# One layer of a hybrid decoder on eight cores: x ahead of the indexer weights, own tokens scaled out of PSUM, and a split last output half

## The chip, the cores and the metric

The kernel runs as one program on all eight NeuronCores of a Trainium2 chip. A core has TensorE (matmuls, written into PSUM), VectorE, ScalarE and GpSimd (elementwise work), SyncE (which issues most transfers) and 16 DMA engines. The engines run their own instruction lists side by side and wait for one another on semaphores. In the profile they are PE (PEld for its weight loads), DVE, ACT, POOL and SP. The time of a run is that of the slowest of the eight cores, in microseconds (us) on the device.

## The reference

The layer takes a sequence x of 1024 tokens of width 1024 and one conditioning vector c. Cut to what matters here:

```
shift, scale, gate = split(W_ada silu(c) + b_ada)
h = rmsnorm(x) * (1 + scale) + shift
cb, cc, cx, cz, q, k, v, az, qi, ki, wi = split(h @ W_in)
conv  = cb * causal_conv3(cc * cx)
score = sum over 8 heads of wi * relu(qi . layernorm(ki))      # indexer
attn  = softmax over the 256 best keys of (q . k / 8 - slope * distance) @ v
y = group_rmsnorm(concat(conv, attn)) * g * silu(concat(cz, az))
out = rmsnorm(x + gate * (y @ W_out)) * final_gain
```

All of it is float32. The indexer's selection must be the reference's, so the products ahead of it are made in parts: an operand is split into a high part, rounded to the matmul's fast format, and a low part that holds the rest, and three products (high by high, high by low, low by high) are summed.

## The kernel before

Each core computes the output of 128 tokens (its own) and, for that, the keys and values of all 1024. x arrives transposed and rolled, so that the own tokens are the last 128 of the 1024 columns; with two more ahead of them for the convolution they are 130. The model width of 1024 is cut into eight slices of 128 (`kt`). There is no planner: the lists of the engines are written out by hand, one function per engine, and their order is the schedule.

**Load stage.** SyncE issues the loads in one list (`load_ada`, `load_x`, `load`, lines 372 to 427): the constants, the indexer weights `w_ki`, then in turn a slab of W_ada, a slice of x and slabs of W_in, 512 KB each. Weight slabs go through a ring of five slots; a slab's slot is loaded again when its last user is done (`w_used`). For each slice VectorE multiplies a slab of W_ada by silu(c) and sums (`modulate`, line 823), which gives 1 + scale of that slice. ScalarE makes the high part of x by that scale (`scaled_high`, line 573), VectorE the low part (`scaled_low`, line 835). TensorE then does, per slice, four matmuls for the indexer key (`index_key`, lines 1138 and 1139) and six for each of the key slabs `k0` and `k1` (`first_keys`, which calls `keys`, lines 1125 to 1128). `k1` starts with slice 1, where slice 0 is caught up. ScalarE makes the high part of every weight slab (`slab_high`, line 577), GpSimd the low part (`slab_low`, line 476). Squares of x are summed on ScalarE and VectorE, and at slice 6 TensorE sums them over the partitions (line 1163) and spreads the reciprocal roots into the two halves of the PSUM tile `ps_m` (line 1172).

**Root and own tokens.** ScalarE copies the roots from `ps_m` to `r_all` (line 606). VectorE runs `shift(0)` to `shift(7)`, the `modulate` of the other half of W_ada; between `shift(3)` and the rest stand the product of the own 130 columns of x with their roots (line 897, signalled by `own_scaled`), the scaling of the indexer key (901) and of `k1` (`keys_scaled`, 866), and `own_halves_low(0)` (887). Shifts 4 to 7 read silu(c) from a PSUM bank that ScalarE fills (643). `keys_low(1)` (871) follows shift 5. ScalarE applies scale and shift to the own tokens (`own_shifted`, 619). TensorE waits for `r_copied`, fills in the first products of `k2` (`keys_parts`), then waits for the own tokens' low part and for `keys_low(1)` and projects the indexer queries (`project_slab`, 1189 to 1191). Then come the shift's part of the indexer key (1225), its centring (1233) and normalisation (`z_k`, 920), its transposes (1246), and the scores of eight heads (1283, 1284), the first of them into `ps_p`. A search by bits over the scores, the values, the gates, the convolution and the attention follow.

**End.** `project_out` (1397) multiplies y by W_out slab by slab into two halves of 512 columns in `ps_p`; the last two slabs go half by half. For each half VectorE multiplies by the gate (1096) and adds x (1097), ScalarE sums the squares (796). Then VectorE multiplies by the final gain (1103), ScalarE takes the root (799), VectorE scales both halves (1108), and SyncE stores each (445).

## Time and profile before

| what | us |
|---|---|
| three runs | 246.5, 264.65, 265.6 (median 264.65) |
| the profiled execution | 246.29 |
| its span on core 7, the slowest | 244.5 |
| its spans on the other seven cores | 238.9 to 241.6 |
| TensorE busy on core 7 | 216.1 (88%) |
| VectorE | 188.7 (77%) |
| ScalarE | 120.1 (49%) |
| GpSimd | 100.7 (41%) |

The span of a core runs from its first to its last instruction; the time of the execution is a little longer. A busy share is an average over stages that differ, so it says little of what an edit in one stage is worth: the timeline of that stage says it. "Idle before" in a row is how long the engine had stood still ahead of that instruction, with what ended it. Consecutive matmuls overlap in the records, so their distance counts and not their length.

### The profile page before, as it was taken

The page shows a single profiled execution, that of the slowest core. Times are in us where ns is not written, and L with a number is a line of the kernel's source. Part 1 is how long each engine was busy: PE and PEld are TensorE (multiplying, and loading weights), DVE is VectorE, ACT ScalarE, POOL GpSimd, SP SyncE. Part 2 cuts the span into 40 slices and gives each one's busy share as a digit, 9 for nine tenths or more (in the row PEclk, how much of TensorE's full clock was granted, in tenths as well). Part 3 has the DMA queues.
Part 4 walks back from the last instruction along what each step waited for, and adds up shares of the span by engine and source line. Part 5 has one row for each costly group of instructions (what it writes and reads, how often), then busy time and mean ns, then how long its engine had stood idle before and what let it go on. Part 6 is the DMA issues. An engine that isn't in the chain of part 4 may idle for free.

```text
span 244.5 us, 3054 instructions; the slowest of 8 cores (238.9 to 244.5 us)
## 1 busy us (share of the span) xinstructions
PE 216.1 (88%) x1083; PEld 169.8 (69%) x1083; DVE 188.7 (77%) x335; ACT 120.1 (49%) x172; POOL 100.7 (41%) x118
## 2 busy tenths in 40 slices
PE   3069998991997979999999999999999999999990
PEld 2048876881796848888888847876788998996430
DVE  1279999799575589999999999999974537998025
ACT  6383476349575699239351034154306454675101
POOL 7663000033650765995947331999120344100000
PEclk9999999999799999999999999999999999999997
DMA  6999999999652000191182736466359844100002
GB/s 118 286 345 294 292 337 334 348 340 310 230 180 78 0 0 3 8 346 74 8 337 78 267 109 238 149 194 208 135 154 310 317 169 124 52 0 1 0 0 86
DMA packets 12595, 41.94 MB, mean 172 GB/s; under 512 B 1442, under 2 KB 1442, under 8 KB 12580
## 3 DMA queue, kind: packets, MB, share of 16 engines
q1 hardware_dynamic: 12580, 41.75, 52.2%
q8 instruction: 8, 0.13, 0.2%
q14 instruction: 7, 0.06, 0.1%
HBM read 41.22 MB, written 0.52 MB: 171 GB/s over the span
## 4 chain that ended last, share of the span: by engine, by line
PE 73%; DMA 8%; DVE 8%; issue 4%; SPq 4%; ACT 2%; DVEq 0%
PE ps_l L1269 13%; DMA x_in<-xt 8%; PE ps_p L1356 6%; PE ps_p L1397 6%; PE ps_m L1387 5%; PE ps_m L1269 4%; PE ps_m L1312 3%; PE ps_l L1200 3%; PE ps_p L1189 3%; PE ps_p L1190 2%; PE ps_p L1191 2%; PE ps_l L1125 2%; PE ps_l L1126 2%; PE ps_l L1128 2%; SPq L391 2%
## 5 line engine op out<-in xcount | busy, mean ns | idle before, releaser
L476 POOL TENSOR_TENSOR ring_lo<-ring_raw,ring_hi 128x1024 fp32r<-128x1024 f32 x19 | 45.3, 2397 | 64.3 <-ACT ring_hi L577 64.3
L970 DVE TENSOR_SCALAR_CACHE_REDUCE over<-score,cand 128x1024 bf16<-128x1024 f32 x25 | 31.9, 1277 | 0.6
L1269 PE MATMUL ps_l<-wv_hi,h_both 128*128 128x512 f32 x96 | 30.7, 394 | 0.0
L577 ACT ACTIVATE ring_hi<-ring_raw 128x1024 fp32r<-128x1024 f32 x19 | 19.7, 1055 | 8.4 <-DMA ring_raw<-stream 8.3
L528 POOL TENSOR_TENSOR late_b<-late_b,ring_raw 128x1024 f32<-128x1024 f32 x8 | 19.5, 2434 | 9.8 <-DMA late_b<-gate_bias 8.8
L1269 PEld LDWEIGHTS ps_l<-wv_hi,h_both 128*128 128x128 f32 x96 | 18.0, 188 | 4.1 <-issue 0.2
L1269 PE MATMUL ps_l<-wv_lo,h_both 128*128 128x512 f32 x48 | 18.7, 390 | 0.0
L1035 DVE TENSOR_TENSOR pt<-ps_l,pt 128x512 fp32r<-128x512 f32 x16 | 10.3, 685 | 9.4 <-ACT pt L752 9.4
L1356 PE MATMUL ps_p<-h_raw,ring_raw 128*128 128x130 f32 x128 | 15.2, 276 | 0.5 <-ACT late_b L740 0.5
L1387 PEld LDWEIGHTS ps_m<-v_s,pt 128*128 128x128 f32 x128 | 15.2, 192 | 0.5 <-DVE pt L1035 0.2
L1356 PEld LDWEIGHTS ps_p<-h_raw,ring_raw 128*128 128x128 f32 x128 | 14.9, 191 | 0.9 <-ACT late_b L740 0.7
L1387 PE MATMUL ps_m<-v_s,pt 128*128 128x128 f32 x128 | 15.5, 274 | 0.0
L573 ACT ACTIVATE h_both<-x_in,mod 128x1024 fp32r<-128x1024 f32 x8 | 9.2, 1149 | 12.4 <-DMA x_in<-xt 9.8
L1138 PE MATMUL ps_l<-h_both,wki_cat 128*128 128x512 f32 x16 | 7.5, 467 | 8.7 <-DVE h_both L835 8.7
L1189 PE MATMUL ps_p<-ring_hi,h_own 128*128 128x512 f32 x24 | 10.4, 432 | 4.9 <-issue 4.9
L835 DVE SCALAR_TENSOR_TENSOR h_both<-x_in,mod,h_both 128x1024 fp32r<-128x1024 f32 x8 | 10.2, 1280 | 5.1 <-ACT h_both L573 4.9
L1125 PE MATMUL ps_l<-h_both,ring_hi 128*128 128x512 f32 x32 | 13.2, 413 | 0.9 <-POOL ring_lo L476 0.7
L685 ACT ACTIVATE v_s<-ps_l,root 128x512 fp32r<-128x512 f32 x6 | 4.1, 688 | 19.7 <-PE ps_l L1269 19.7
L823 DVE CUSTOM_DVE_ANT_0 ada<-ada,ps_m,vec 128x1024 f32<-128x1024 f32 x8 | 10.2, 1276 | 4.4 <-DMA ada<-w_ada 4.4
L1128 PE MATMUL ps_l<-h_both,ring_lo 128*128 128x512 f32 x32 | 13.0, 405 | 0.0
L1126 PE MATMUL ps_l<-h_both,ring_hi 128*128 128x512 f32 x32 | 13.0, 405 | 0.0
L752 ACT ACTIVATE pt<-ps_l 128x512 fp32r<-128x512 f32 x16 | 8.7, 591 | 8.6 <-PE ps_l L1200 8.6
(242 smaller groups left out, 555.0 us busy)
## 6 DMA issues: line engine op xcount, KB each, us to landing
ring_raw<-stream SPq DMA_DIRECT2D x42, 512.0 KB, 4.3
ada<-w_ada SPq DMA_DIRECT2D x16, 512.0 KB, 19.9
x_in<-xt SPq DMA_DIRECT2D x8, 512.0 KB, 17.6
wv_raw<-w_v SPq DMA_DIRECT2D x4, 512.0 KB, 12.0
late_b<-stream SPq DMA_DIRECT2D x3, 512.0 KB, 7.6
late_a<-stream SPq DMA_DIRECT2D x2, 512.0 KB, 9.8
k_raw<-w_k SPq DMA_DIRECT2D x1, 512.0 KB, 21.4
late_b<-xo SPq DMA_DIRECT2D x1, 512.0 KB, 3.9
```

Source lines behind the costliest of these rows:

```text
L476: G.tensor_tensor(part(ring_lo, name), part(ring_raw, name), part(ring_hi, name).bitcast(F32), ALU.subtract).then_inc(w_low, 1)
L528: G.tensor_tensor(gate_part, gate_part, part(ring_raw, f"g{k}", k=2, n=HALF), ALU.add).then_inc(gate_added, 1)
L577: A.activation(part(ring_hi, name), part(ring_raw, name), ACT.Copy).then_inc(w_high, 1)
L970: link(V.tensor_scalar(junk[:], score[:], cand[:, 0:1].bitcast(F32), 0.0, ALU.is_ge, ALU.add, accum_out=cnt[:, 0:1]))
L1125: T.matmul(dst, hi, h_hi[:, kt, cols(half)], start=(kt == 0), stop=False)
L1126: ins = T.matmul(dst, hi, h_lo[:, kt, cols(half)], start=False, stop=False)
L1128: ins = T.matmul(dst, lo, h_hi[:, kt, cols(half)], start=False, stop=(kt == KT - 1))
L1189: T.matmul(dst, own_tok(kt, 1), hi[:, j, :], start=(kt == 0), stop=False)
L1269: ins = T.matmul(dst, h[:, kt, tok], w[:, kt, :], start=(i == 0), stop=(i == 3 * KT - 1))
L1356: last = T.matmul(ps_p[:, a, 0:CW], slab[:, kt, :], own_raw[:, kt, :], start=(kt == 0), stop=(kt == KT - 1))
L1387: last = T.matmul(dst, pt[:, h % 2, half, kt * P:(kt + 1) * P], v_s[:, kt, h, :], start=(kt == 0 and half == 0), stop=(kt == NT - 1 and ha ...
L1397: last = T.matmul(ps_p[:, half, :], yt[:, kt, :], slab[:, half, :], start=(kt == 0), stop=(kt == KT - 1))
```

## The change

It has five parts.

1. **Loads.** The first W_ada slab and the first x slice are issued ahead of `w_ki`. ScalarE makes the high part of `w_ki` after that of the first x slice, in two pieces on either side of the high part of `k0`, and GpSimd waits for each piece by itself.
2. **First keys.** The first slice of a key slab does the products with its high part as soon as that is there, and those with its low part after a wait of their own. `k1` starts with slice 2 and catches up slices 0 and 1 there.
3. **Own tokens.** VectorE's product reads the roots from `ps_m` right after `shift(2)`, ahead of `shift(3)`. ScalarE copies the roots in two halves, and the second half, whose bank VectorE reads, waits for that product. GpSimd waits for it ahead of the low part of `qi0`. TensorE and the scaling of the indexer key wait for both halves.
4. **Order of two steps.** `keys_low(1)` moves ahead of `shift(5)` on VectorE; five slices of the filler, not four, go ahead of TensorE's wait.
5. **Output.** The output is made in three pieces, one of 512 and two of 256 columns, each in a bank of its own; the sums of squares follow in three. VectorE multiplies the first half by the gain, ScalarE scales it by the root and issues its store. The second half gets gain and root in one operation of VectorE, and SyncE stores it.

```diff
@@ -48,6 +48,7 @@
 
+QUARTER = HALF // 2
 SLAB = 1024
@@ -332,6 +335,14 @@
 
+        def bank_of_out(i):
+
+            return (ps_p[:, 0, :], ps_p[:, 1, 0:QUARTER], ps_l[:, 0, HALF:HALF + QUARTER])[i]
+
+        def out_piece(t, i):
+
+            return (t[:, 0, :], t[:, 1, 0:QUARTER], t[:, 1, QUARTER:])[i]
+
         def sq_slot(kt):
@@ -390,9 +401,9 @@
 
-            sp.dma_start(wki_raw[:].rearrange("p k n -> p (k n)"), w_ki).then_inc(ki_in, 16)
             load_ada(0, 0)
             load_x(0)
+            sp.dma_start(wki_raw[:].rearrange("p k n -> p (k n)"), w_ki).then_inc(ki_in, 16)
             load("k0")
@@ -440,9 +451,8 @@
                          ).then_inc(late_in, 16)
-            for h in range(2):
-                sp.wait_ge(out_done, h + 1)
-                sp.dma_start(out[:, h * HALF:(h + 1) * HALF], scaled[:, h, :]).then_inc(stored[h], 16)
+            sp.wait_ge(out_done, 1)
+            sp.dma_start(out[:, HALF:], scaled[:, 1, :]).then_inc(stored[1], 16)
             for h in range(2):
@@ -482,10 +492,11 @@
 
-            pool.wait_ge(ki_w_high, 2)
+            pool.wait_ge(ki_w_high, 1)
             G.tensor_tensor(wki_cat[:, :, HD:P], wki_raw[:, :, 0:HD], wki_cat[:, :, 0:HD].bitcast(F32),
                             ALU.subtract).then_inc(ki_w_low, 1)
             slab_low("k0")
+            pool.wait_ge(ki_w_high, 2)
             G.tensor_tensor(wi_cat[:, :, HEADS:], wki_raw[:, :, HD:KIW], wi_cat[:, :, 0:HEADS].bitcast(F32),
@@ -495,6 +506,7 @@
 
+            pool.wait_ge(own_scaled, 1)
             for i in range(4):
@@ -578,14 +590,14 @@
             A.activation(tiny[:, 0:1], eps[:], ACT.Sqrt)
-            act.wait_ge(ki_in, 16)
-            A.activation(wki_cat[:, :, 0:HD], wki_raw[:, :, 0:HD], ACT.Copy).then_inc(ki_w_high, 1)
-            A.activation(wi_cat[:, :, 0:HEADS], wki_raw[:, :, HD:KIW], ACT.Copy).then_inc(ki_w_high, 1)
             act.wait_ge(silu_spread, 1)
...
             scaled_high(0)
+            act.wait_ge(ki_in, 16)
+            A.activation(wki_cat[:, :, 0:HD], wki_raw[:, :, 0:HD], ACT.Copy).then_inc(ki_w_high, 1)
             slab_high("k0")
+            A.activation(wi_cat[:, :, 0:HEADS], wki_raw[:, :, HD:KIW], ACT.Copy).then_inc(ki_w_high, 1)
             square(0)
@@ -603,7 +615,9 @@
             act.wait_ge(r_spread, 1)
-            A.activation(in_halves(r_all[:]), ps_m[:], ACT.Copy).then_inc(r_copied, 1)
+            A.activation(r_all[:, 0:HALF], ps_m[:, 0, :], ACT.Copy).then_inc(r_copied, 1)
+            act.wait_ge(own_scaled, 1)
+            A.activation(r_all[:, HALF:S], ps_m[:, 1, :], ACT.Copy).then_inc(r_copied, 1)
             slab_high("qi0")
@@ -791,12 +805,17 @@
             mixed(3, CT + 3, KT, ps_m[:, 0, :])
-            for h in range(2):
-                act.wait_ge(out_added, h + 1)
-                A.activation(fin_sq[:, h, :], result[:, h, :], ACT.Square, accum_out=fin[:, h:h + 1]).then_inc(fin_squared, 1)
+            for i in range(3):
+                act.wait_ge(out_added, i + 1)
+                A.activation(out_piece(fin_sq, i), out_piece(result, i), ACT.Square, accum_out=fin[:, i:i + 1]).then_inc(fin_squared, 1)
             act.wait_ge(fin_base, 1)
-            act.wait_ge(fin_squared, 2)
-            A.activation(fin[:, 3:4], fin[:, 1:2], ACT.Sqrt, scale=1.0 / DM, bias=fin[:, 2:3]).then_inc(fin_root, 1)
+            act.wait_ge(fin_squared, 3)
+            A.activation(fin[:, 5:6], fin[:, 2:3], ACT.Sqrt, scale=1.0 / DM, bias=fin[:, 4:5]).then_inc(fin_root, 1)
+            act.wait_ge(fin_inverse, 1)
+            act.wait_ge(gain_done, 1)
+            A.activation(scaled[:, 0, :], scaled[:, 0, :], ACT.Copy, scale=fin[:, 6:7]).then_inc(first_done, 1)
+            act.wait_ge(first_done, 1)
+            act.dma_start(out[:, 0:HALF], scaled[:, 0, :]).then_inc(stored[0], 16)
 
@@ -892,10 +911,11 @@
             shift(2)
+            dve.wait_ge(r_spread, 1)
+            V.tensor_tensor(h_raw[:, :, 0, :], x_in[:, :, OWN - HALO:S],
+                            ps_m[:, 1, HALF - CW:HALF].unsqueeze(1).to_broadcast([P, KT, CW]), ALU.mult).then_inc(own_scaled, 1)
             shift(3)
-            dve.wait_ge(r_copied, 1)
-            V.tensor_tensor(h_raw[:, :, 0, :], x_in[:, :, OWN - HALO:S],
-                            r_all[:, OWN - HALO:S].unsqueeze(1).to_broadcast([P, KT, CW]), ALU.mult).then_inc(own_scaled, 1)
+            dve.wait_ge(r_copied, 2)
             dve.wait_ge(ki_mm, 1)
@@ -903,8 +923,8 @@
             shift(4, ps_l[:, 0, :])
+            keys_low(1)
             shift(5, ps_l[:, 0, :])
-            keys_low(1)
             shift(6, ps_l[:, 0, :])
@@ -1091,21 +1111,22 @@
             dve.wait_ge(gate_copied, 1)
-            for h in range(2):
-                dve.wait_ge(out_mm, h + 1)
-                link(V.tensor_tensor(result[:, h, :], ps_p[:, h, :], gate_all[:, h, :], ALU.mult))
-                V.tensor_tensor(result[:, h, :], result[:, h, :], x_own[:, h, :], ALU.add).then_inc(out_added, 1)
+            for i in range(3):
+                dve.wait_ge(out_mm, i + 1)
+                link(V.tensor_tensor(out_piece(result, i), bank_of_out(i), out_piece(gate_all, i), ALU.mult))
+                V.tensor_tensor(out_piece(result, i), out_piece(result, i), out_piece(x_own, i), ALU.add).then_inc(out_added, 1)
 
             dve.wait_ge(fin_squared, 1)
-            V.tensor_scalar(fin[:, 2:3], fin[:, 0:1], 1.0 / DM, EPS, ALU.mult, ALU.add).then_inc(fin_base, 1)
-            for h in range(2):
-                dve.wait_ge(out_added, h + 1)
-                V.tensor_tensor(scaled[:, h, :], result[:, h, :], final_gain[:, h, :], ALU.mult).then_inc(gain_done, 1)
+            link(V.tensor_scalar(fin[:, 3:4], fin[:, 0:1], 1.0 / DM, EPS, ALU.mult, ALU.add))
+            dve.wait_ge(fin_squared, 2)
+            V.scalar_tensor_tensor(fin[:, 4:5], fin[:, 1:2], 1.0 / DM, fin[:, 3:4], ALU.mult, ALU.add).then_inc(fin_base, 1)
+            dve.wait_ge(out_added, 3)
+            V.tensor_tensor(scaled[:, 0, :], result[:, 0, :], final_gain[:, 0, :], ALU.mult).then_inc(gain_done, 1)
             dve.wait_ge(fin_root, 1)
-            link(V.reciprocal(fin[:, 4:5], fin[:, 3:4]))
-            dve.wait_ge(gain_done, 2)
-            for h in range(2):
-                V.tensor_scalar(scaled[:, h, :], scaled[:, h, :], fin[:, 4:5], None, ALU.mult).then_inc(out_done, 1)
+            V.reciprocal(fin[:, 6:7], fin[:, 5:6]).then_inc(fin_inverse, 1)
+            dve.wait_ge(fin_inverse, 1)
+            V.scalar_tensor_tensor(scaled[:, 1, :], result[:, 1, :], fin[:, 6:7], final_gain[:, 1, :], ALU.mult,
+                                   ALU.mult).then_inc(out_done, 1)
 
@@ -1142,11 +1163,14 @@
                 if kt == 0:
-                    pe.wait_ge(w_low, SPLIT[f"k{c}"] + 1)
+                    pe.wait_ge(w_high, SPLIT[f"k{c}"] + 1)
                     if c == 1:
                         pe.wait_ge(centre_done, 1)
+                    for half in range(2):
+                        keys(c, kt, half, (0,))
+                    pe.wait_ge(w_low, SPLIT[f"k{c}"] + 1)
                 for half in range(2):
-                    last = keys(c, kt, half)
+                    last = keys(c, kt, half, (0, 1) if kt else (1,))
                 if kt == KT - 1:
@@ -1162,9 +1186,10 @@
                     last.then_inc(x_mm, 1)
-                if kt == 1:
+                if kt == 2:
                     first_keys(1, 0)
-                if kt >= 1:
+                    first_keys(1, 1)
+                if kt >= 2:
                     first_keys(1, kt)
@@ -1211,10 +1236,10 @@
 
-            pe.wait_ge(r_copied, 1)
+            pe.wait_ge(r_copied, 2)
             pe.wait_ge(k2_high, 1)
             keys_parts(2, 0, 0)
-            keys_parts(2, 1, 0, 0, 4)
+            keys_parts(2, 1, 0, 0, 5)
             pe.wait_ge(own_low, 1)
@@ -1225,7 +1250,7 @@
             last.then_inc(ki_bias_mm, 1)
-            keys_parts(2, 1, 0, 4, 6)
+            keys_parts(2, 1, 0, 5, 6)
             pe.wait_ge(own_low, 2)
@@ -1388,13 +1413,13 @@
 
-            def project_out(kt, halves=(0, 1)):
+            def project_out(kt, pieces=range(3)):
 
...
                 slab = part(ring_raw, f"wo{kt}", k=2, n=HALF)
-                for half in halves:
-                    last = T.matmul(ps_p[:, half, :], yt[:, kt, :], slab[:, half, :], start=(kt == 0), stop=(kt == KT - 1))
+                for i in pieces:
+                    last = T.matmul(bank_of_out(i), yt[:, kt, :], out_piece(slab, i), start=(kt == 0), stop=(kt == KT - 1))
                     if kt == KT - 1:
@@ -1439,9 +1464,9 @@
 
-            for half in range(2):
-                project_out(KT - 2, [half])
-                project_out(KT - 1, [half])
+            for piece in range(3):
+                project_out(KT - 2, [piece])
+                project_out(KT - 1, [piece])
 
 
 def kernel(x, c, w_ada, b_ada, w_in, conv_w, conv_b, idx_k_gain, idx_k_bias, mix_norm_gain, w_out, final_gain):
```

## Rows read from the trace of the kernel before

**Rows 1.** Cores view: span and mean granted TensorE clock of a core.

```profile
core 0: 241.6 us, clock 0.988
core 3: 241.3 us, clock 0.996
core 7: 244.5 us, clock 0.987
```

**Rows 2.** Page, chain that ended last, by engine, core 7.

```profile
PE 73%; DMA 8%; DVE 8%; issue 4%; SPq 4%; ACT 2%; DVEq 0%
```

**Rows 3.** Windows view, core 7: busy us (instructions) per engine, clock, DMA share, GB/s.

```profile
100.00:140.00 40.00, 40.00 (x176) 32.78 (x175) 38.02 (x82) 15.00 (x17) 28.52 (x13) 1.00 0.49 171
```

**Rows 4.** Lines L1163 and L1283, core 0: min/median/max ns, first to last start.

```profile
L1163 PE MATMUL ps_m<-ones,sq x16: 164/250/250, 42.5 to 44.1; 128*128 128x1 f32 x16
L1283 PE MATMUL ps_p<-ki_s,qi x6: 389/396/507, 76.4 to 85.6; 128*128 128x512 f32 x6
```

**Rows 5.** The same two lines, core 3.

```profile
L1163 PE MATMUL ps_m<-ones,sq x16: 164/250/250, 43.1 to 44.7; 128*128 128x1 f32 x16
L1283 PE MATMUL ps_p<-ki_s,qi x6: 389/393/505, 75.5 to 84.6; 128*128 128x512 f32 x6
```

**Rows 6.** The same two lines, core 7.

```profile
L1163 PE MATMUL ps_m<-ones,sq x16: 164/250/250, 42.7 to 44.3; 128*128 128x1 f32 x16
L1283 PE MATMUL ps_p<-ki_s,qi x6: 389/391/499, 79.3 to 88.5; 128*128 128x512 f32 x6
```

**Rows 7.** Timeline, core 7, 49 to 61 us: start us, us, what, [idle before].

```profile
49.06 2.39 POOL L476 TENSOR_TENSOR ring_lo<-ring_raw,ring_hi 128x1024 fp32r<-128x1024 f32 x1 [28.31 <-ACT ring_hi L577]
...
49.07 3.48 DVE L897 TENSOR_TENSOR h_raw<-x_in,r_all 128x1040 f32<-128x1040 f32 x1
...
60.96 0.77 PE L1189 MATMUL ps_p<-ring_hi,h_own 128*128 128x512 f32 x1 [4.91 <-issue]
```

**Rows 8.** Timeline, core 3, 48 to 71 us, the same columns.

```profile
48.26 1.05 ACT L577 ACTIVATE ring_hi<-ring_raw 128x1024 fp32r<-128x1024 f32 x1
...
48.94 1.24 DVE L897 TENSOR_TENSOR h_raw<-x_in,r_all 128x1040 f32<-128x1040 f32 x1
50.29 1.22 DVE L901 TENSOR_TENSOR k_raw<-ps_l,r_all 128x1024 f32<-128x1024 f32 x1
59.74 1.27 DVE L823 CUSTOM_DVE_ANT_0 ada<-ada,ps_l,vec 128x1024 f32<-128x1024 f32 x1
...
58.60 0.47 PE L1189 MATMUL ps_p<-ring_hi,h_own 128*128 128x512 f32 x1 [2.22 <-issue]
...
69.09 0.69 DVE L920 TENSOR_TENSOR z_k<-ps_l,root_k 128x512 f32<-128x512 f32 x1
70.88 1.03 PE L1246 MATMUL ps_l<-ident,z_k 128*64 128x128 f32 x8
```

**Rows 9.** Windows and timeline, core 0, after TensorE's stop.

```profile
58.10:61.40 3.30, 3.30 (x8) 2.65 (x9) 2.36 (x4) 1.37 (x3) 2.65 (x2) 0.50 1.01 344
...
58.04 0.70 PE L1189 MATMUL ps_p<-ring_hi,h_own 128*128 128x512 f32 x1 [2.22 <-issue]
61.52 0.40 PE L1191 MATMUL ps_p<-ring_hi,h_own 128*128 128x512 f32 x1
```

**Rows 10.** Timeline, core 0, load stage.

```profile
13.63 1.28 DVE L823 CUSTOM_DVE_ANT_0 ada<-ada,ps_m,vec 128x1024 f32<-128x1024 f32 x1 [0.51 <-DMA ada<-w_ada]
22.06 1.27 DVE L835 SCALAR_TENSOR_TENSOR h_both<-x_in,mod,h_both 128x1024 fp32r<-128x1024 f32 x1
...
40.09 0.50 PE L1138 MATMUL ps_l<-h_both,wki_cat 128*128 128x512 f32 x1 [0.65 <-DVE h_both L835]
```

**Rows 11.** Timeline, core 7, the end.

```profile
239.38 1.28 DVE L1103 TENSOR_TENSOR late_a<-late_a,late_b 128x512 f32<-128x512 f32 x2
240.78 0.88 DVE L1108 TENSOR_SCALAR late_a<-late_a,fin 128x512 f32<-128x512 f32 x2
241.29 0.83 SPq L445 DMA_DIRECT2D out<-late_a  x2
```

More of the change, by code:

```diff
@@ L280, in build @@
         out_done = sem("out_done")
+        fin_inverse = sem("fin_inverse")
+        first_done = sem("first_done")
         silu_saved = sem("silu_saved")
```

## The prediction

> **What bounds the kernel now.** I read the spans of the eight cores first, because the time is that of the slowest. Core 7 ends at 244.5 us and core 3 at 241.3 [rows 1]. The profiled execution took 246.29 us, 1.8 more than its slowest span, and all sums below are made against it. It lies by the lowest of the three runs shown (246.5); their median, 264.65, is that of the two long ones, and I predict for an execution like the profiled one.
>
> The chain of waits is 73% TensorE [rows 2]. By stages it is sharper: from 100 to 140 us TensorE is busy 40.00 of 40.00 us with 176 matmuls, 0.227 us each [rows 3]. Behind the first scores nothing but TensorE counts, and a core that gets there earlier ends earlier by as much. On cores 0, 3 and 7 the first score (L1283 into `ps_p`) starts at 76.4, 75.5 and 79.3, and the spans 241.6, 241.3 and 244.5 end 165.2, 165.8 and 165.2 later [rows 1, 4, 5, 6]. So the cores differ only ahead of it. The sums of squares (L1163) start at 42.5, 43.1 and 42.7; from there to the first score core 3 needs 32.4, core 0 33.9 and core 7 36.6 us.
>
> The timelines of that stretch say why. On core 7 the own-token product (L897, two inputs in SBUF) starts at 49.07, 0.01 after GpSimd's `ring_lo` (L476), and takes 3.48 us: it ends 1.1 after GpSimd does. TensorE then stands still for 4.91 us [rows 7]. On core 3 the same product came first and took 1.24; TensorE stood still 2.22 [rows 8]. Core 0 also stood 2.22, but the granted clock is 0.50 (the 1.2 GHz level) over the next 3.30 us, with 8 matmuls of 0.41 in it [rows 9]. Eight at the full level take 1.8 us, so the fall cost 1.5: that is the difference between cores 0 and 3. Of the seven cores with about that stop four fell, three did not.
>
> **The own tokens.** The product now reads `ps_m` instead of `r_all`, ahead of shift(3), and GpSimd waits for it. No row shows this operand pair at this size. L901, with one PSUM and one SBUF input, takes 1.22 [rows 8], the blocked one 3.48 [rows 7]: these are the ends. I take 1.24, since GpSimd is held off by a wait. Core 7 gains 2.24 here; a core that was not blocked gains nothing from it. GpSimd's new wait delays `qi0`'s low part by what the product takes; TensorE needs that part only after `k_low`, so it is covered.
>
> VectorE's total from the root to shift(7) is the same; only the order differs. ScalarE pays: it must now put the second half of the copy into `r_all` and the `qi0` copy behind the product, by the `qi0` copy's 1.05 [rows 8] some 1.6 us, where the product comes only 1.2 earlier (one shift). So the four token shifts, the silu copy and the keys' high parts come 0.3 to 0.4 later. Behind them shift(4) waits.
>
> `keys_low(1)` goes ahead of shift(5), so its result, on which TensorE waits at L1189, comes one shift (1.2) earlier less that delay: about 1.0 on core 3. With 26 instead of 24 filler matmuls (+0.45) the stop shrinks from 2.22 to about 0.7, and I expect no fall of the clock there. But shift(7) still ends at 61.0 to 61.3 on core 3 (59.74 + 1.27 before, rows 8), and the key bias, the centred keys and `z_k` hang on it. Before, `z_k` was ready at 69.78 and TensorE came to it only at 70.88 [rows 8]: 1.1 us of cover. So TensorE's lead survives until `z_k` (then about 70.1) catches it. I take 0.45 saved; ends 0 (`z_k` later than I think) and 1.05. This makes 31.9 us from squares to first score on every core: -0.5 on core 3, -2.0 on core 0 (no fall), -4.7 on core 7.
>
> **The load stage.** The first x slice moves one transfer forward, the indexer weights two back. The bytes ahead of the second ada slice are the same, and VectorE waits for that slice until 13.63 on core 0 [rows 10]; whatever the front gains is waiting there. ScalarE's and GpSimd's indexer parts move into the same gap. I take 0; ends -0.5 (the idle 0.51 there) and +0.5.
>
> TensorE's order is the dear part. The twelve matmuls of `k1` on slices 0 and 1 were done before the third slice was needed; now they come after its indexer part. The third slice's low half is ready when L835 ends, 23.33 on core 0 [rows 10]. From there to the indexer part of slice 6 TensorE now has 28 + 3x16 = 76 matmuls, at 0.227 some 17.3 us: 40.7. VectorE released that part at 40.09, when TensorE had idled 0.65 [rows 10]. So the sums start 0.5 later (0.6 less the restart) on cores like 0 and 3. On core 7, whose VectorE was later, 0.1.
>
> And it opens a stop. TensorE had done the 64 matmuls of slices 2 to 5 at 39.44 (40.09 less 0.65), so it began them near 24.9. Without the twelve (2.7 us at the full level, 4.9 at the low one) it comes there at 22.2 or 20.0 and waits until 23.3: 1.1 to 3.3 us idle. After 2.22 idle the clock had dropped on four of seven cores. A fall costs 1.5 us [rows 9], and TensorE, now the bound of this stage, can't make it up.
>
> [...]
>
> **The tail.** The last output half goes in two quarters, so only a quarter's product and addition come after the last matmul, but VectorE, with six operations instead of four, is the limit: one on 512 columns takes 0.64 [rows 11], and I estimate some 0.4 for 256. The last addition ends about where it did. One of the two gain products and the two scalings (0.88) leave VectorE's path: the first half is scaled on ScalarE, the second gets gain and scale in one operation of about 0.64 [rows 11], 0.24 less than the two scalings took. Both stores are then issued at once instead of some 0.4 apart (0.83 for two, rows 11). Against that stand 16 more matmul instructions on TensorE (0 to 0.8; 0.1 taken, as cadence goes with the columns). A store issued by ScalarE is in no trace. Its issue is bounded by half and by the whole of SP's 0.83 for two; I take half, the same work on another queue. Gains of 0.2 and 0.1 (the overlap of the issues, most of which the last landing hides) less 0.1: -0.2, ends -0.8 and +0.8.
>
> **Sum.** Core 3: 43.1 + 0.5 + 31.9 + 165.8 - 0.2 = 241.1. Core 0: 42.5 + 0.5 + 31.9 + 165.2 - 0.2 = 239.9. Core 7: 42.7 + 0.1 + 31.9 + 165.2 - 0.2 = 239.7. Without any fall at the new stop the slowest gives 241.1 + 1.8 = 242.9. If core 3 falls: 244.4; if one like core 0 does, 243.2. With at least one of the late cores likely to fall, the forecast is **243.6 us**, 1.1% faster: core 7's 4.7 us are won, and then the next core decides. Its own range is 243.0 to 244.6. Chance 0.46.
>
> **Rivals.**
> 1. No fall at the new stop: 242.7. For it: three of seven cores kept the clock through 2.22 us. Against it: it must hold on all the late cores at once. 0.24.
> 2. The early x slice does reach VectorE's chain, and the keys' lead survives whole: core 3 gains 0.5 in the load stage, 0.6 more before the scores and 0.6 more in the tail, so 242.9 - 1.7 = 241.2. Against it: the wait for ada at 13.63 [rows 10]. 0.13.
> 3. Slower than before: TensorE's clock falls in the load stage and stays low, because each group of 16 matmuls ends in a wait. One low matmul costs 0.18 us more (0.41 against 0.227). From 19 on (3.4 us, core 3 from 241.1 to 244.5) the change loses; with 24, 247.2; with all 76, 256.6. For it: TensorE is now the bound there. Against it: at 61.52 core 0 was back at 0.40 after eight [rows 9]. 0.09.
> 4. The middle does not do what it says: the product or another VectorE operation with two SBUF inputs still lands behind a GpSimd one on some core, and the 2.24 stays: 245.5 to 246.5. For it: own_halves_low now falls near the end of a GpSimd slab. Against it: the wait on `own_scaled`. 0.08.
>
> **The numbers.** The rivals and the ends of the unknown terms give 240.8 to 247.0, which leaves out a part of 2 and of 3. A change of 2% is about what a measurement of this kernel can tell from none; faster by it means below 241.4, slower above 251.2. Faster 0.14 (most of rival 2, a little of 1), slower 0.04 (the far end of 3), within 2% 0.82.
>
> **What would show it.** Own-token product at about 1.24 on all eight cores, and GpSimd's `qi0` low part behind it. TensorE's stop before L1189 below 1 us. A TensorE stop of 1.1 to 3.3 us near 20 to 23, matmuls at half speed soon after on some cores, and the sums of squares 0.5 to 2.2 later than 42.5 to 43.1. From there to the first score about 31.9 on every core, so that the spread of the spans comes from the sums alone. The last two stores issued within 0.1 of each other. It is wrong if the sums start earlier, if the interval stays over 33, or if the ScalarE store lands later than SP's did.

## The result and the profile after

The changed kernel is slightly slower: the ratio of its executions to those of the kernel before is 1.0055, with a 95% interval of 1.0029 to 1.0081. So the forecast's direction is wrong, though the difference lies within the 2% that it took for no difference. Its 16 undisturbed executions took 244.31 to 247.54 us (mean 246.3), the 11 of the kernel before 243.77 to 246.5 (mean 245.2). In many executions here, whatever the kernel, pairs of neighbouring cores were granted 0.81 of the full clock for much of the span, which then mostly takes over 260 us; the executions without it are called undisturbed, groups 1 and 2 below have hardly any of those and compare the others with one another, and "cores at full level" are those with a mean granted clock above 0.96 (in a profile, those at 1.00 in the stretch spoken of, outside a fall).

The profiled execution is the fastest of the 16, 244.31 us. That it lies near the 243.6 forecast is luck of the draw. The cores view (span, mean granted clock), three of its eight lines:

```profile
core 1: 239.8 us, clock 0.993
core 3: 242.4 us, clock 0.990
core 6: 242.5 us, clock 0.985
```

Core 7, the slowest before [rows 1], now ends at 240.2. The slowest are cores 3 and 6, and again nothing but the time of the first score tells them from core 1. The sums of squares and the first score (min/median/max ns, first to last start) on cores 1, 2 and 6, to be read against [rows 4 to 6]:

```profile
L1187 PE MATMUL ps_m<-ones,sq x16: 164/250/250, 42.3 to 43.9; 128*128 128x1 f32 x16
L1308 PE MATMUL ps_p<-ki_s,qi x6: 389/395/499, 74.5 to 83.7; 128*128 128x512 f32 x6
...
L1187 PE MATMUL ps_m<-ones,sq x16: 164/250/250, 42.1 to 43.7; 128*128 128x1 f32 x16
L1308 PE MATMUL ps_p<-ki_s,qi x6: 389/398/501, 75.9 to 85.1; 128*128 128x512 f32 x6
...
L1187 PE MATMUL ps_m<-ones,sq x16: 164/250/250, 44.8 to 46.4; 128*128 128x1 f32 x16
L1308 PE MATMUL ps_p<-ki_s,qi x6: 389/398/506, 77.1 to 86.3; 128*128 128x512 f32 x6
```

Core 1 needs 32.2 us from the sums to the score, core 2 33.8; core 6 needs 32.3 but began 2.5 later than core 1. From the first score to the end all eight take 165.2 to 165.5. So two losses are to be found, one ahead of the sums on core 6, one behind them on cores 2 and 3. (A "fall" below is a drop of the granted clock to the half level, 0.50 or 1.2 GHz; a window that is only partly at that level shows a value between.)

**Ahead of the sums.** TensorE's timeline, first core 1, then core 6 (start us, us, what, idle before), and the windows view of the same stretch (busy us and instructions of PE, PEld, DVE, ACT, POOL, then the granted clock). All of it is one kernel, two cores:

```profile
22.64 0.50 PE L1159 MATMUL ps_l<-h_both,wki_cat 128*128 128x512 f32 x1 [2.52 <-DVE h_both L854]
22.98 0.39 PE L1160 MATMUL ps_l<-h_both,wki_cat 128*128 128x512 f32 x1
24.00:27.30 3.30, 3.30 (x16) 2.72 (x15) 3.16 (x3) 1.99 (x2) 0.00 (x0) 1.00 1.05 331
...
23.59 0.79 PE L1159 MATMUL ps_l<-h_both,wki_cat 128*128 128x512 f32 x1 [2.75 <-DVE h_both L854]
24.18 0.63 PE L1160 MATMUL ps_l<-h_both,wki_cat 128*128 128x512 f32 x1
24.00:27.30 3.30, 3.30 (x9) 2.59 (x9) 3.16 (x5) 2.10 (x2) 0.00 (x0) 0.54 0.99 322
```

Both cores stand still ahead of slice 2, for 2.52 and 2.75 us. That stop is new. Core 1 keeps the clock and does 16 matmuls in the window from 24.00 to 27.30, core 6 does 9 at 0.54. Of the 2.5 us that core 6 is late, 0.9 are there before, since VectorE released its slice 2 at 23.53 and that of core 1 at 22.59. The fall is worth the other 1.6: from that release to the sums core 6 takes 21.3 us, and each of the other seven cores takes 19.7.

**Behind the sums.** The timeline of core 0, which lost nothing there:

```profile
48.17 1.23 DVE L915 TENSOR_TENSOR h_raw<-x_in,ps_m 128x1040 f32<-128x1040 f32 x1
51.13 2.41 POOL L486 TENSOR_TENSOR ring_lo<-ring_raw,ring_hi 128x1024 fp32r<-128x1024 f32 x1 [29.59 <-ACT ring_hi L589]
58.05 0.47 PE L1214 MATMUL ps_p<-ring_hi,h_own 128*128 128x512 f32 x1 [0.78 <-issue]
59.71 0.19 PEld L1214 LDWEIGHTS ps_p<-ring_hi,h_own 128*128 128x128 f32 x1 [0.47 <-POOL ring_lo L486]
61.73 1.09 PE L1250 MATMUL ps_l<-mod,wki_raw 128*64 128x1 f32 x16 [0.35 <-DVE mod L842]
63.81 0.50 PE L1214 MATMUL ps_p<-ring_hi,h_own 128*128 128x512 f32 x1 [0.33 <-DVE h_own L906]
```

The product out of PSUM takes 1.23, GpSimd's slab comes behind it, and TensorE's stop ahead of the queries is 0.78 against 2.22 [rows 8] and 4.91 [rows 7]; no core falls there. But three short waits follow that the kernel before did not have: 0.47 of the weight loads for GpSimd's slab (the matmuls lose some 0.2 by it), 0.35 for `mod` ahead of the key bias, 0.33 for `h_own`. Between the last two stand only the 16 one-column products and two fillers. On core 2 the clock falls just there, timeline and windows:

```profile
62.37 0.79 PE L1214 MATMUL ps_p<-ring_hi,h_own 128*128 128x512 f32 x1 [0.33 <-DVE h_own L906]
62.97 0.63 PE L1215 MATMUL ps_p<-ring_lo,h_own 128*128 128x512 f32 x1
62.40:65.70 3.30, 3.30 (x9) 2.72 (x10) 2.18 (x2) 3.19 (x3) 3.23 (x2) 0.50 0.77 295
```

The window of 3.3 us is at the half clock throughout, as in [rows 9], and the interval from sums to score is 33.8 where it strikes and 32.25 where it does not: 1.55 us. Core 3 falls in the same place.

**The end** (core 6). VectorE's products and additions take 0.69 on 512 columns and 0.42 on 256 (0.64 and some 0.4 were taken), and stand in one row behind the last matmuls; the last addition starts at 236.73, and both stores are issued together. ScalarE's store lands later, 2.9 to 3.1 us after its issue on the eight cores against 2.6 to 2.9 for SyncE's:

```profile
234.72 1.03 PE L1422 MATMUL ps_l<-late_a,yt 128*128 128x256 f32 x4
236.73 0.42 DVE L1117 TENSOR_TENSOR late_a<-late_a,late_b 128x256 f32<-128x256 f32 x1
238.31 0.72 ACT L816 ACTIVATE late_a<-late_a,fin 128x512 f32<-128x512 f32 x1 [0.23 <-DVE fin L1126]
238.32 0.75 DVE L1128 SCALAR_TENSOR_TENSOR late_a<-late_a,fin,late_b 128x512 f32<-128x512 f32 x1
239.07 0.40 ACTq L818 DMA_DIRECT2D out<-late_a  x1
239.09 0.36 SPq L455 DMA_DIRECT2D out<-late_a  x1
```

Over its 16 undisturbed executions with eight cores each, the spans of the changed kernel go with the mean clock: 240.6 us on the 30 cores at 0.990 or more, 242.4 on 47 from 0.982, 243.6 on 36 from 0.974, 244.9 on 15 below. A step is 1.2 to 1.8 us, about what one fall costs in the two places above. I read the steps as none (now and then one), one, two and more falls; only one of the 16 has a trace. The time of the execution is that of the unluckiest of eight cores.

### The profile page after: what moved, and what is told of

Read it like the earlier page. It is cut to its first block, busy times and chain, and to the rows that moved or that the text cites. A ratio compares the mean times of both kernels' runs of the same rounds, so it can differ in the third digit from the quotient of the medians.

```text
span 242.5 us, 3095 instructions; the slowest of 8 cores (239.8 to 242.5 us)
## 1 busy us (share of the span) xinstructions
PE 215.5 (89%) x1099; PEld 172.2 (71%) x1099; DVE 184.4 (76%) x336; ACT 121.4 (50%) x176; POOL 100.5 (41%) x118
## 4 chain that ended last, share of the span: by engine, by line
PE 69%; DVE 16%; DMA 5%; ACT 5%; SPq 2%; issue 1%; DVEq 0%; ACTq 0%
PE ps_l L1294 14%; PE ps_p L1381 6%; DMA ada<-w_ada 5%; PE ps_m L1294 5%; PE ps_p L1422 4%; DVE ada L842 4%; PE ps_m L1412 3%; PE ps_m L1337 3%; PE ps_l L1146 3%; PE ps_l L1147 3%; PE ps_l L1149 3%; PE ps_p L1214 2%; PE ps_p L1215 2%; PE ps_p L1216 2%; PE ps_l L1225 2%; DVE logit L1049 1%
## 5 line engine op out<-in xcount | busy, mean ns | idle before, releaser
L990 DVE TENSOR_SCALAR_CACHE_REDUCE over<-score,cand 128x1024 bf16<-128x1024 f32 x25 | 31.9, 1277 | 0.6
L1049 DVE CUSTOM_DVE_ANT_0 logit<-ps_l,score 128x1024 f32<-128x1024 f32 x8 | 9.7, 1217 | 3.9 <-PE ps_l L1368 3.9
L1159 PEld LDWEIGHTS ps_l<-h_both,wki_cat 128*128 128x128 f32 x16 | 3.5, 218 | 12.9 <-POOL wki_cat L496 8.0
```

Source lines behind the costliest of these rows:

```text
L990: link(V.tensor_scalar(junk[:], score[:], cand[:, 0:1].bitcast(F32), 0.0, ALU.is_ge, ALU.add, accum_out=cnt[:, 0:1]))
L1049: V.tensor_tensor_reduce(logit[:, h % 2, :], ps_l[:, 0, :], score[:], -SLOPE[h], 3e38, ALU.add, ALU.min, neg_max[:, h:h + 1]).then_inc(mas ...
L1159: T.matmul(dst, wki_cat[:, kt, :], h_hi[:, kt, cols(half)], start=(kt == 0), stop=False)
```

## The experiments

The theory they test: the granted clock falls at two new places, behind the stop ahead of slice 2 (23 to 28 us; late `k1` order) and behind the key bias (60 to 68 us; two fillers, that is, two matmuls of `k2` where the kernel before has four), each on part of the cores, differently in each execution. The rivals are named in the expectations: the new end with its store from ScalarE, an early x slice that matters, a late order that costs whatever the clock does.

### Group 1, one part undone at a time

The ratios are to the kernel before; the whole change did not run beside these kernels. Of the 64 cores in the profiles of this group and the next, 40 were at full level to 28 us; the other 24 went to 0.81 between 23.0 and 27.2 us.

**The kernel before, once more** (no edit).

> The kernel before, run again for the spans and clocks of all eight cores over many executions. Theory (TensorE's clock falls at stops, on cores drawn anew each time, and the slowest core decides): most cores near 241 us at a mean clock of 0.987 to 0.996, one fall each on about half of them, a core at 244 to 245 now and then where GpSimd's qi0 slab gets ahead of the own-token product; the slowest core about 1 us under that of the changed kernel. Rival (the spread comes from transfers and not from the clock): spans do not go with the mean clock of the core.

Ratio 0.9974 (0.9921 to 1.0027): this is what the method gives for no change. With no undisturbed execution the spans expected of it could not be seen. No core is below full level between 20 and 23 us, and between 23 and 28 us none falls to the half level.

**k1 early**, the rest of the change kept:

```
-                if kt == 2:
+                if kt == 1:
                     first_keys(1, 0)
-                    first_keys(1, 1)
-                if kt >= 2:
+                if kt >= 1:
                     first_keys(1, kt)
```

> The changed kernel with TensorE's old order of k1 (it starts with slice 1). Theory: the stop of 2.4 to 2.8 us ahead of slice 2 goes, no core falls there, the sums of squares start 0.5 to 1.0 us earlier on every core, and the slowest core comes 1.0 to 2.0 us earlier: about 244.6 against 246.5 of the changed kernel, 0.2 to 0.6 under the kernel before. Rival (the order of k1 does not matter, what costs is the end or the own-token part): the same time as the changed kernel within 0.4 us.

Ratio 1.0017 (0.9973 to 1.0062). In time this told nothing. In the trace it did: no stop over 0.95 us between 18 and 28 us, no fall there, sums of squares at 42.1 to 43.7.

**Four fillers**, `k1` late as in the change:

```
-            keys_parts(2, 1, 0, 0, 5)
+            keys_parts(2, 1, 0, 0, 4)
...
-            keys_parts(2, 1, 0, 5, 6)
+            keys_parts(2, 1, 0, 4, 6)
```

> The changed kernel with four slices of the filler ahead of TensorE's wait, as before, and two behind the bias matmuls. Theory: the stop ahead of the indexer queries grows from 0.78 to 1.2 us, which is too short for a fall, and the dense work between the bias matmuls and the third query slab grows by 0.46, so the falls seen at 63 us on cores 2 and 3 go: cores with a late fall vanish and the slowest is 0.5 to 1.0 us earlier than that of the changed kernel. Rival (the late fall comes from the one-column bias matmuls, 1.0 us, whatever stands beside them): same falls at 63, same time.

Ratio 1.0022 (0.9987 to 1.0056). Five of eight cores fell between 23 and 28 us, behind stops of 2.73 to 2.76 us; the sums came at 44.3 to 46.3 on them and at 43.5 to 45.2 on the others, some of which were at 0.81 by then.

**The old end** (halves, both stores on SyncE), the rest of the change kept:

```
-            sp.wait_ge(out_done, 1)
-            sp.dma_start(out[:, HALF:], scaled[:, 1, :]).then_inc(stored[1], 16)
+            for h in range(2):
+                sp.wait_ge(out_done, h + 1)
+                sp.dma_start(out[:, h * HALF:(h + 1) * HALF], scaled[:, h, :]).then_inc(stored[h], 16)
...
-            act.dma_start(out[:, 0:HALF], scaled[:, 0, :]).then_inc(stored[0], 16)
...
-            for i in range(3):
-                dve.wait_ge(out_mm, i + 1)
+            for h in range(2):
+                dve.wait_ge(out_mm, h + 1)
```

> The changed kernel with the old end: two halves, two scalings on VectorE, both stores by SyncE. Theory: the end is worth nothing either way, first score to end of span 165.2 instead of 165.3 to 165.4, time within 0.3 us of the changed kernel. Rival (ScalarE's store and the split output cost the time): 1 us or more earlier than the changed kernel.

Ratio 1.0026 (0.9985 to 1.0067), and again five cores fell, between 22.8 and 28.6 us. The interval holds both no change and the whole change's 1.0055, so it does not decide on the end; group 3 does.

### Group 2, the stop and the fillers

**k1 early**, the same kernel again.

> The whole change with one part undone: k1's block for x slice 1 stands ahead of slice 2's products again, as in the kernel before. Theory (the granted clock falls on part of the cores after the new 2.4 to 2.8 us stop ahead of slice 2, and again near 61 to 64 us; each fall costs 1.3 us of the core it strikes, and the slowest of eight cores sets the time): no stop over 1 us and no fall between 20 and 28 us on any core, sums of squares 0.3 to 0.8 us earlier on a core that did not fall; the falls near 61 to 64 us stay. About 245.0 us, ratio 0.996 to 1.001 to the kernel before. Rival A (the new end with its store from ScalarE costs the time): ratio 1.004 to 1.007, as the whole change. Rival B (the k1 order is the whole gain that was hoped for and only the load order costs): ratio 1.005 or more.

Ratio 0.9994 (0.9944 to 1.0044), no fall between 20 and 28 us. Cores 2 and 3, still at full level to 50 us, fell at 64 us. The early place is gone, the late one stays.

**The stop filled**, the order of the change kept:

```
             for kt in range(KT):
+                if kt == 2:
+                    for i in range(10):
+                        T.matmul(ps_p[:, 0, :], part(ring_hi, "k0", k=KT, n=P)[:, 0, :], h_hi[:, 0, cols(0)], start=True,
+                                 stop=True)
                 index_key(kt)
```

> The whole change with ten products of no use (128x512, into the first half of ps_p, which is free there) put ahead of slice 2's products, so that TensorE works through most of the new stop; everything else, the order of k1 too, stays. Theory: the stop of 2.4 to 2.8 us shrinks to under 0.7 us, no core falls between 20 and 28 us, the sums of squares stay 0.3 to 0.8 us later than before the change; about 245.5 us, ratio 0.998 to 1.003. Rival A (the end): ratio 1.004 to 1.007. Rival C (the falls have nothing to do with the stop): falls between 23 and 28 us on some cores all the same, ratio 1.005.

Ratio 1.002 (0.9974 to 1.0066). The time does not decide between the theory and rival A. The trace speaks against rival C: stops of at most 0.51 us are left ahead of slice 2, and no core fell there. Six of the eight went to 0.81 at 23.0 to 24.4 us, though; group 4 has the same with all eight at full level.

**k1 early and four fillers** (the first two edits together):

> The whole change with two parts undone: k1 early as above, and four filler products instead of two behind the bias products (with a stop ahead of qi0 that is 0.23 us longer). Theory: falls at both places go or become rare, no fall on at least six of eight cores of the profile, the distance from the sums of squares to the first score 32.2 to 32.5 us on those; 243.6 to 244.4 us, ratio 0.991 to 0.997, faster than the run with k1 early alone by 0.6 to 1.3 us. Rival A (the end): 1.004 to 1.007. Rival D (the falls near 61 to 64 us have nothing to do with the two missing products): the same time as with k1 early alone, and falls there on two or more cores.

Ratio 0.9941 (0.9916 to 0.9966): faster than the kernel before, with the new end and its ScalarE store in it, so rival A falls. (The plain means of all its 12 executions and all 34 of the kernel before give 0.9953.) The four cores at full level to 50 us went through the key bias without a fall, where cores 2 and 3 had fallen in the run before the last.

**Late k1 alone**, put on the kernel before:

```
-                if kt == 1:
+                if kt == 2:
                     first_keys(1, 0)
-                if kt >= 1:
+                    first_keys(1, 1)
+                if kt >= 2:
                     first_keys(1, kt)
```

(with the split of the first key block into high and low parts).

> The kernel before with one part of the change alone: k1's blocks for slices 0 and 1 behind slice 2's, and k1's and k0's first block split in high and low parts. The loads keep the old order. Theory: a stop of 1.1 to 2.8 us between 20 and 25 us, a fall behind it on one to five cores, sums of squares 0.5 us later without a fall and 2 to 3 us later with one, and the old fall behind the stop ahead of qi0 stays; 246.0 to 248.5 us, ratio 1.003 to 1.013. Rival A (the end alone costs): ratio 0.998 to 1.002.

Ratio 1.0023 (0.999 to 1.0056), below the range that was expected and not told from no change. The trace shows the mechanism without the rest of the change: stops of 2.2 to 2.8 us, six of eight cores fell. Windows, core 2:

```profile
23.60:26.90 3.30, 3.30 (x9) 2.61 (x8) 3.16 (x5) 2.10 (x2) 0.00 (x0) 0.50 0.96 330
```

### Group 3, what the other parts are worth

From here on I compare the mean span of the cores at full level (with its standard error). The kernel before has 241.29 (0.19, 62 cores) on this chip.

**The old end on top of k1 early and four fillers** (the edits above together).

> The load stage and the own-token part of the change, with k1 early, four filler products, and the old end (two halves, both stored from SyncE). Theory (the end is worth 0 to 0.2 us either way): the same ratio as the run of this group that has the new end, within 0.003, near 0.994. Rival A (the new end with its store from ScalarE costs the time that the change lost): 0.003 to 0.005 below the run with the new end, near 0.990.

240.31 us (0.17, 36 cores).

**The own-token part alone**, on the kernel before:

```
+            pool.wait_ge(own_scaled, 1)
...
+            dve.wait_ge(r_spread, 1)
+            V.tensor_tensor(h_raw[:, :, 0, :], x_in[:, :, OWN - HALO:S],
+                            ps_m[:, 1, HALF - CW:HALF].unsqueeze(1).to_broadcast([P, KT, CW]), ALU.mult).then_inc(own_scaled, 1)
             shift(3)
...
+            keys_low(1)
             shift(5, ps_l[:, 0, :])
-            keys_low(1)
```

(with the copy into `r_all` in halves).

> The kernel before with the own-token part of the change alone (product out of PSUM, r_all in two halves, GpSimd's wait, keys_low(1) ahead of shift(5)) and four filler products. Theory (the gain of the whole change is the fall that goes with the 2.22 us stop ahead of qi0, and the load stage gives nothing): stop ahead of qi0 1.0 to 1.3 us, no fall behind it, ratio 0.992 to 0.996, about the run with k1 early and four. Rival E (the early x slice carries the gain): ratio 0.998 to 1.001.

240.49 us (0.14, 34 cores). Stop ahead of the queries 1.05 to 1.24 us, no fall behind it.

**The old order of the loads**, the rest as with k1 early and four fillers:

```
+            sp.dma_start(wki_raw[:].rearrange("p k n -> p (k n)"), w_ki).then_inc(ki_in, 16)
             load_ada(0, 0)
             load_x(0)
-            sp.dma_start(wki_raw[:].rearrange("p k n -> p (k n)"), w_ki).then_inc(ki_in, 16)
```

(and the indexer copies back at their old places).

> The run with k1 early and four fillers, with the order of the loads of the kernel before (indexer weights first) on SyncE, ScalarE and GpSimd. Theory: the same as with x first within 0.002, near 0.994; sums of squares at the same 42 to 43.5 us. Rival E (the early x slice carries the gain): 0.003 or more above the run with x first.

240.55 us (0.12, 46 cores); sums at 41.7 to 42.6.

**k1 early and four fillers**, as base.

> The whole change with k1 early and four filler products, as base for the other three of this group. Theory: 0.992 to 0.996 of the kernel before; no fall between 20 and 28 us nor between 60 and 68 us on at least six cores. Where a die runs at full level throughout: core spans of 239 to 241.5 us with no fall, a clock of 0.99 or more on them.

240.59 us (0.12, 52 cores); three undisturbed executions at 243.44, 244.13 and 244.62. In the profiled one all eight cores need 32.23 to 32.30 us from the sums to the first score, and none falls ahead of it.

The four are alike within 0.3 us and 0.7 to 1.0 below the kernel before. So the early x slice (0.04) and the new end (0.28, under twice its error of 0.2) are worth nothing that can be told; the own-token part alone gains as much as all of them together. Rival E falls, and so does rival A, by which the old end would have been 0.7 us or more faster.

### Group 4, each place by itself at full level

The kernel before: 241.66 us (0.20, 62 cores) on this chip.

**The whole change.**

> The whole change once more, as base of this group. Theory: of the cores that run at full level, some fall near 23 to 28 us and some near 60 to 68 us (granted clock 0.60 to 0.95 in those stretches), mean span of such cores 242 to 243 us; ratio to before 1.002 to 1.008.

242.50 us (0.24, 38 cores), 0.84 over the kernel before. Five cores fell at 23 to 28 us, three at 63 to 70, two of these in both places. Windows of one of these (core 3):

```profile
23.00:28.00 5.00, 5.00 (x17) 3.90 (x16) 4.86 (x7) 2.10 (x2) 0.00 (x0) 0.66 1.01 328
64.00:68.00 4.00, 3.89 (x14) 3.44 (x15) 2.85 (x5) 3.31 (x4) 3.80 (x2) 0.59 0.89 270
```

**Late k1, four fillers.**

> The whole change with four filler products (0 to 4 ahead of qi0, 4 to 6 behind the bias products): k1 stays late, the stop ahead of slice 2 stays. Theory: falls between 23 and 28 us on one to six of the cores at full level, none between 60 and 68 us; mean span of cores at full level 241 to 242.3 us, between the whole change and the run with both undone (240.6); ratio 0.998 to 1.004. Rival D (four fillers do nothing): falls near 60 to 68 us as in the whole change.

241.88 us (0.19, 48 cores). Four cores fell at the early place, a fifth one slice earlier (behind a stop of 2.32 us that the order of `k1` does not touch), none at the late one, so rival D falls. The sums come at 42.4 to 42.5 on the three cores that kept the clock and at 43.9 to 45.3 on the four. Part of that is that slice 2 came later there: from its release by VectorE to the sums the three take 19.7 us and the four 21.0 to 21.3, so a fall costs 1.3 to 1.6. Windows of core 7:

```profile
23.00:28.00 5.00, 4.42 (x12) 3.53 (x13) 4.86 (x6) 2.10 (x2) 0.00 (x0) 0.66 1.03 332
64.00:68.00 4.00, 4.00 (x26) 3.33 (x25) 2.65 (x4) 3.92 (x5) 3.29 (x3) 1.00 0.92 355
```

**Early k1, two fillers.**

> The whole change with k1 early and the two fillers that it has. Theory: no fall between 20 and 28 us on any core, falls near 60 to 68 us on one to five of the cores at full level; mean span of cores at full level 240.8 to 242 us; ratio 0.996 to 1.002. Rival F (only the late k1 order costs): no fall at 60 to 68 us, the same as with both undone, 240.6 us.

241.04 us (0.14, 50 cores). No core fell early; four of the six at full level fell late, so rival F falls as to the mechanism. Its mean is nearer to the runs with both undone than I expected: 0.62 below the kernel before against their 0.70 to 0.98. Core 3, windows and timeline:

```profile
23.00:28.00 5.00, 5.00 (x24) 4.07 (x23) 4.86 (x6) 2.74 (x3) 0.00 (x0) 1.00 1.01 334
64.00:68.00 4.00, 4.00 (x18) 3.59 (x17) 2.84 (x3) 2.70 (x3) 4.00 (x2) 0.57 0.82 283
...
61.38 1.09 PE L1249 MATMUL ps_l<-mod,wki_raw 128*64 128x1 f32 x16 [0.35 <-DVE mod L842]
63.46 0.51 PE L1213 MATMUL ps_p<-ring_hi,h_own 128*128 128x512 f32 x1 [0.33 <-DVE h_own L906]
64.42 0.63 PE L1213 MATMUL ps_p<-ring_hi,h_own 128*128 128x512 f32 x1
```

With four fillers the wait of 0.33 is gone (the same stretch on core 1 of the run before this one: the bias products at 60.58 behind 0.37 of idle, and the queries at 62.67 with none).

**The stop filled, four fillers**, `k1` late.

> The whole change with k1 late, ten products of no use in the stop ahead of slice 2, and four filler products. Theory (the late order costs by the fall, not by its place in the queue): no fall at either place, sums of squares at 42.3 to 44 us, mean span of cores at full level 240.6 to 241.4 us; ratio 0.993 to 0.998. Rival G (the late order delays the sums of squares whatever the clock does): falls gone, yet a mean of 242 us or more.

241.13 us (0.14, 46 cores). No fall at either place; the sums at 42.4 to 43.6. The mean is 0.75 us below that with the stop open (error 0.24). Its five undisturbed executions took 244.40 to 246.05. Rival G falls: with the order of the change and without the stop the loss is gone. Core 5, windows and timeline; L1182 are the ten products that keep TensorE at work:

```profile
23.00:28.00 5.00, 4.49 (x21) 3.71 (x21) 4.85 (x6) 2.10 (x2) 0.00 (x0) 1.00 1.03 338
64.00:68.00 4.00, 4.00 (x27) 3.60 (x26) 2.85 (x3) 3.28 (x4) 4.00 (x2) 1.00 0.72 257
...
20.59 2.43 PE L1182 MATMUL ps_p<-h_both,ring_hi 128*128 128x512 f32 x10
23.52 0.50 PE L1159 MATMUL ps_l<-h_both,wki_cat 128*128 128x512 f32 x1 [0.51 <-DVE h_both L854]
```

**Taken together.** In the six profiles with `k1` late and the stop open, 26 of 48 cores fell behind it; in the twelve with `k1` early or the stop filled, none of 96 between 20 and 28 us, 72 of them at full level all that time. Which of the 48 fell goes with the length of the stop: of the 28 that stood still for 2.73 to 2.88 us 26 fell, of the 20 with 1.00 to 2.71 none did. The longest of these 20 stops, on core 5 of the whole change, with its window (PE alone, then the granted clock):

```profile
22.89 0.50 PE L1159 MATMUL ps_l<-h_both,wki_cat 128*128 128x512 f32 x1 [2.71 <-DVE h_both L854]
23.00:28.00 5.00, 5.00 (x22) 1.00 0.99 329
```

This is a count for this one place and no limit for others: ahead of the queries three cores fell after 2.22 us in the kernel before, and one slice earlier one fell after 2.32.

Behind the key bias 9 of 22 cores at full level fell with two fillers, none of 40 with four. With four fillers the stop ahead of the queries is longer, too, 1.23 against 0.78; which of the two keeps the clock, no run separates.

## Why the prediction was wrong

**The step that failed** is the price of the falls. The sum has one fall of one core, at the new stop, and none at all behind the key bias ("31.9 us from squares to first score on every core"). The runs show falls at the stop on 26 of 48 cores and behind the bias on 9 of 22, so that most executions should have a core with one or two of them. On the chip of group 4 that turned a gain into 0.84 us lost: the late `k1` order costs 1.46 us of mean span there (242.50 against 241.04, error 0.28; 0.5 of it is the order itself, see below), the two moved fillers 0.62 (242.50 against 241.88, error 0.31).

**The starting point.** The sum was made against one execution of 246.29 us, in which core 7 stood 4.91 us. That was near the top of what the kernel before does (243.77 to 246.5). Against their mean of 245.2 the forecast of 243.6 is a gain of 1.6, not 2.7. I knew the three times only, and took the one profile for typical.

**The own tokens: right in the parts, wrong in the sum.** The product takes 1.23, on core 7 too (1.24); GpSimd's slab comes behind it; the stop is 0.78 against "about 0.7"; no fall behind it. What failed here is "I take 0.45 saved" and the 31.9. It is 32.25 without a fall, so 0.1 saved. I let TensorE's lead run until `z_k`; it ends earlier, at the key bias. This is a TensorE instruction, it waits for shift(7), whose end I had taken for unmoved, and all of TensorE's work stands behind it in the queue. On core 0 it ends 18.15 us after the first sum, 17.93 before. Core 3 before reached the bias at 61.55 without idling, 0.5 after the end of shift(7); core 0 after waits 0.35 there.

**What I did not look at: the stretch behind the bias.** Two fillers moved ahead of the stop were booked as +0.45 there and nothing here. Two were left between the one-column products and the next wait, and 9 of 22 cores lost 1.55 us. Thus the change removed one place of falls (five of eight cores in [rows 1]'s execution) and put another 4 us later.

**The k1 order: right mechanism, mis-sized.** The stop was forecast at 1.1 to 3.3 us and is 2.3 to 2.8 on most cores; the sums were forecast 0.5 later and are: from VectorE's release of slice 2 to the sums TensorE takes 19.7 us with the late order, stop filled or not, and 19.2 with the early one, on most cores that stay at full level. A fall was priced at 1.5 us and costs 1.3 to 1.6 here. Falls on part of the cores were forecast too. The Trainium skill (TensorE: Matmul & The Clock Gate, section on HAM oscillation) describes a kernel whose clock falls at every one of its waits between groups of matmuls, waits longer than these; here it is 26 of 48 cores, and nearly all of those that stood still for 2.73 us or more. The term failed in what it was made into. I added a fall to single cores, 3 or 0, and chose a value between "243.2" and "244.4". With about half of the cores falling at one place and two in five at the other, I expect nearly every execution to have a core with one fall, and many one with two.

**The load order and the end: right.** I took 0 for the loads (measured 0.04) and -0.2 for the end with either sign possible (measured nothing that can be told).

**The rivals.** "No fall" did not come; nor did the early x slice reach VectorE's chain. (The first rival's 242.7 should have been the 242.9 of the sum.) The slower rival was named with the wrong mechanism: the clock does not stay low, on every core at full level it is back within 3.5 us. What makes the kernel slower is how many places and cores there are, not how long each lasts. The fourth, a product that still lands behind a GpSimd slab, did not come: 1.23 or 1.24 us on all eight cores. Of the three signs of being wrong two came: on the fallen cores 2 and 3 the interval stays at 33.8, and the ScalarE store does land 0.2 to 0.3 later than SyncE's, which costs nothing that can be told (165.2 to 165.5 from score to end, 165.1 to 165.8 before).

**What stays open.** The parts do not add up exactly. The own-token part gains 0.80 on the chip of group 3; with 1.46 and 0.62 lost on that of group 4 the sum is 1.3 lost, measured 0.84. Each of these differences carries an error of about 0.3, and the 0.81 that sets in late in some spans (below) is in all means. With `k1` early the two fillers seem to cost less (0.62 below the kernel before, against 0.70 to 0.98 on the other chip), though their falls are as plain in the trace. Why of two cores with the same stop one falls and one does not, as ahead of the queries in the kernel before (2.22 us on six cores, three of which fell), no run shows.

The version to keep is the change with `k1` early and four fillers (0.9941, 0.9916 to 0.9966, to the kernel before; it did not run beside the whole change). The own-token part alone does as well in group 3, with far less edited.

## What to carry to other kernels

Before moving work out of TensorE's queue, list the waits that stand behind the places it leaves: the same filler can be worth more in front of a short wait behind one-column products than in a longer stop elsewhere. On eight cores price a stop by the share of cores that fall at it, read beside the length of each one's stop, and by the slowest of eight, not by one core's row. And ask what each instruction of the in-order queue waits for, not only the chain that you have in mind: a lead ends at the first of them whose input did not get earlier.

## What was not expected of the hardware

A wait of 0.33 us, with 16 one-column products (1.09 us) and another wait of 0.35 ahead of it, was followed on 9 of 22 cores by the same 3.3 us at half clock as stops of 2.2 us and more; while a single stop of 1.23 us between dense matmuls, in the four-filler kernels, was followed by none on any core at full level.

The 0.81 strikes pairs of neighbouring cores (0 and 1, 2 and 3 and so on), not whole dies: in 178 executions of the changed kernel and the experiments no pair had one core with a mean clock above 0.96 and the other below, while the two pairs of one die differed in that 50 times. It did not only come early in a span, either: in groups 3 and 4 some pairs went from 1.00 to 0.81 at 225 us while others, in the same execution, stayed at 1.00 to 235 us. Windows of core 0 with the stop filled and four fillers (busy us and instructions of PE, granted clock):

```profile
222.00:224.00 2.00, 2.00 (x10) 1.00 0.00 0
226.00:228.00 2.00, 2.00 (x8) 0.81 0.00 0
```

From the first score to the end such cores took 166.7 to 167.0 us and the others 165.3 to 165.5.
